# Low parts of 28 more weight units by an adding transfer onto ScalarE's negated rounding

**Profiler page.** The page is one execution under the profiler, slowest core; times in us unless marked ns, Lnnn a source line. Parts: engine busy times, 40 slices in busy tenths (PEclk is TensorE's granted clock), DMA queues, the critical chain, the costliest instruction groups (busy, mean ns, idle before and its releaser), DMA issues.

```text
span 2927.2 us, 38035 instructions
## 1 busy us (share of the span) xinstructions
PE 2855.3 (98%) x13848; PEld 2361.8 (81%) x13848; DVE 1706.5 (58%) x2553; ACT 1120.6 (38%) x1685; POOL 263.2 (9%) x301
## 2 busy tenths in 40 slices
PE   7999999999999999999999999999999999999998
PEld 6888888888888888878888887688888875888887
DVE  5554535885588665654454568565444576553445
ACT  4332334563456432223332345443232346432222
POOL 1000000000000100001000011124511110200001
PEclk9999999999999999999999999999999999999999
DMA  4322232222222233332322366213332310233332
GB/s 151 101 87 89 90 108 80 65 65 78 81 65 65 73 108 95 100 95 86 91 96 86 93 159 137 58 58 123 94 101 86 107 60 22 66 94 101 97 95 89
DMA packets 73422, 263.11 MB, mean 90 GB/s; under 512 B 8144, under 2 KB 10192, under 8 KB 72656
## 3 DMA queue, kind: packets, MB, share of 16 engines
q1 hardware_dynamic: 68112, 241.89, 27.2%
q0 software_dynamic: 3168, 11.54, 2.1%
q10 hardware_dynamic: 2016, 7.96, 0.8%
HBM read 259.26 MB, written 2.10 MB: 89 GB/s over the span
## 4 chain that ended last, share of the span: by engine, by line
PE 87%; DVE 5%; issue 3%; ACT 3%; POOL 1%; DMA 0%; DVEq 0%; ACTq 0%; POOLq 0%
PE ps L323 18%; PE ps L325 18%; PE ps L324 18%; PE ps L594 2%; PE ps L595 2%; PE ps L596 2%; PE ps L902 2%; PE ps L816 2%; PE ps L818 1%; PE ps L817 1%; ACT w_high L278 1%; DVE w_low L285 1%; PE ps L617 1%; PE ps L1446 1%; PE ps L1448 1%
## 5 line engine op out<-in xcount | busy, mean ns | idle before, releaser
L285 DVE TENSOR_TENSOR w_low<-raw,w_high 128x1024 fp32r<-128x1024 f32 x435 | 539.6, 1246 | 417.8 <-ACT w_high L278 411.3
L323 PE MATMUL ps<-h_high,w_high 128*128 128x512 f32 x1872 | 736.6, 393 | 3.4 <-DVE arena L1032 1.7
L325 PE MATMUL ps<-h_high,w_low 128*128 128x512 f32 x1872 | 729.4, 390 | 0.0
L324 PE MATMUL ps<-h_low,w_high 128*128 128x512 f32 x1872 | 729.2, 390 | 0.0
L278 ACT ACTIVATE w_high<-raw 128x1024 fp32r<-128x1024 f32 x456 | 477.8, 1051 | 447.0 <-PE ps L325 204.3
L323 PEld LDWEIGHTS ps<-h_high,w_high 128*128 128x128 f32 x1872 | 352.0, 188 | 75.2 <-DVE arena L1032 2.5
L325 PEld LDWEIGHTS ps<-h_high,w_low 128*128 128x128 f32 x1872 | 351.6, 188 | 73.8
L324 PEld LDWEIGHTS ps<-h_low,w_high 128*128 128x128 f32 x1872 | 352.0, 188 | 70.1
L323 PE MATMUL ps<-y_high,w_high 128*128 128x512 f32 x640 | 250.4, 391 | 0.4
L324 PE MATMUL ps<-y_low,w_high 128*128 128x512 f32 x640 | 249.1, 389 | 0.0
L325 PE MATMUL ps<-y_high,w_low 128*128 128x512 f32 x640 | 249.0, 389 | 0.0
(11 more groups left out here) (466 smaller groups left out, 4585.1 us busy)
## 6 DMA issues: line engine op xcount, KB each, us to landing
raw<-stream SPq DMA_DIRECT2D x456, 512.0 KB, 3.6
w_low<-stream POOLq DMA_DIRECT2D x21, 512.0 KB, 7.5
table<-tables_in ACTq DMA_DIRECT2D x5, 1088.0 KB, 6.6
x<-x_in ACTq DMA_DIRECT2D x8, 256.0 KB, 8.3
x_out<-x SPq DMA_DIRECT2D x16, 128.0 KB, 1.7
const<-const_in SPq DMA_DIRECT2D x1, 673.0 KB, 8.1
arena<-ssm_in POOLq DMA_DIRECT2D x1, 512.0 KB, 5.8
params<-params_in ACTq DMA_DIRECT2D x1, 287.0 KB, 6.8
```

The source lines that it names most:

```text
L285: nc.vector.tensor_tensor(w_low[:, u.slot], raw[:, u.raw], w_high[:, u.slot].bitcast(F32), ALU.subtract).then_inc(weights_low, 1)
L323: nc.tensor.matmul(bank, wh, high[:, k], start=k == 0, stop=False)
L324: nc.tensor.matmul(bank, wh, low[:, k], start=False, stop=False)
L325: mm = nc.tensor.matmul(bank, wl, high[:, k], start=False, stop=k == tiles - 1)
```

**Timings so far.**

| what | value |
|---|---|
| time, median of 3 (range) | 2931.73 us (2930.93 to 2931.81) |
| the profiled execution | 2928.99 us, span 2927.2 us |
| busy of the span: PE, PEld, DVE, ACT, POOL | 98%, 81%, 58%, 38%, 9% |
| roundings to `w_high` (L278) | 456, 1051 ns each |
| differences to `w_low` (L285) | 435, 1246 ns each |
| adding transfers `w_low<-stream` | 21, 512 KB each |
| 2400 to 2500 us (stage o): busy PE, DVE, ACT | 91.5, 65.5, 56.6 us |
| last matmul with `w_low` of stage o's tail (L1176) starts at | 2540.6 us |

**Task.**

```python
def swiglu(h, w_gate, w_up, w_down):
    return (jax.nn.silu(h @ w_gate) * (h @ w_up)) @ w_down

def sandwich(x, g_pre, g_post, fn):
    return x + rmsnorm(fn(rmsnorm(x, g_pre)), g_post)

def even_mixer(t, ...):                                   # stage e
    proj = t @ w_in
    y_a = diff_attention(proj[..., :3 * DIFF_WIDTH], ...)
    y_b = conformer_conv(proj[..., 3 * DIFF_WIDTH:], ...)
    return jnp.concatenate([y_a, y_b], axis=-1) @ w_out

def odd_mixer(t, ...):                                    # stage o
    proj = t @ w_in
    y_c = s5_ssm(proj[..., :o1], ...)
    y_d = mla_attention(proj[..., o1:o2], proj[..., o2:o3], proj[..., o3:], ...)
    return jnp.concatenate([y_c, y_d], axis=-1) @ w_out

def layer0(h):
    h = sandwich(h, l0_mix_pre, l0_mix_post, lambda t: even_mixer(t, ...))
    return sandwich(h, l0_ffn_pre, l0_ffn_post, lambda t: swiglu(t, l0_w_gate, l0_w_up, l0_w_down))   # f0

def layer1(h):
    h = sandwich(h, l1_mix_pre, l1_mix_post, lambda t: odd_mixer(t, ...))
    return sandwich(h, l1_ffn_pre, l1_ffn_post, lambda t: swiglu(t, l1_w_gate, l1_w_up, l1_w_down))   # f1

x = first_block(x, ...)                                   # stages a0, b, c, a1
return second_block(x, ...)                               # layer0, then layer1
```

**Patch.** A list `ADDED` names the units whose low part comes by an adding transfer: as before the units 3 to 23 of stage e's count, and now 24 to 31 (the rest of e's tail and the first four units of f0), and 4 to 23 of o's count (o from its fifth unit on, and the first four units of f1). `split_high` writes the negated rounding for them, `split_low` leaves them out, the products wait for the transfer as well, and GpSimd issues the transfers, in the tails between the additions of the norm. The load of `ssm_in` joins the same count. Two semaphores alternate over the transfers, and each transfer waits for the one two before it.

```diff
@@ -276,44 +276,57 @@
             if u.first >= SLOTS:
                 act.wait_ge(units_done, u.count(1 - SLOTS))
             nc.scalar.activation(w_high[:, u.slot], raw[:, u.raw], ACT.Copy).then_inc(weights_high, 1)
+            if added(u):
+                split_negative(act, u)
 
         def split_low(dve, u):
 
             if u.loop is None and u.first >= total:
                 return
+            if added(u):
+                return
+            if u.loop is None and u.first - 1 in ADDED_AT:
+                dve.wait_ge(weights_low, u.first)
             dve.wait_ge(weights_high, u.count(1))
             nc.vector.tensor_tensor(w_low[:, u.slot], raw[:, u.raw], w_high[:, u.slot].bitcast(F32),
                                     ALU.subtract).then_inc(weights_low, 1)
 
-        E_ADD_FROM, E_ADD_TO = FIRST["e"] + AHEAD, FIRST["e"] + 20 + AHEAD
-        low_total = 16 * len([q for q in range(E_ADD_FROM, E_ADD_TO + 1) if q % 2 == 0])
+        TAILS = {name: FIRST[name] + n for name, n in (("e", E_UNITS - 8), ("o", O_UNITS - 8))}
+        ADDED = ([FIRST["e"] + n + AHEAD for n in range(E_UNITS + 1)] + ["ssm"] + [FIRST["o"] + n + AHEAD for n in range(1, O_UNITS + 1)])
+        ADDED_AT = {first: n for n, first in enumerate(ADDED)}
+
+        def added(u):
+
+            return u.loop is None and u.first in ADDED_AT
 
         def split_negative(act, u):
 
-            if u.first == E_ADD_FROM:
-                act.wait_ge(weights_low, E_ADD_FROM)
+            if u.first - 1 not in ADDED_AT:
+                act.wait_ge(weights_low, u.first)
             nc.scalar.activation(w_low[:, u.slot], raw[:, u.raw], ACT.Copy, scale=-1.0).then_inc(weights_low, 1)
 
-        def low_before(n):
-
-            return 16 * len([q for q in range(E_ADD_FROM, n) if q % 2 == n % 2])
-
-        def add_low(pool, u):
-
-            pool.wait_ge(weights_low, u.first + 1)
-            if low_before(u.first) > 0:
-                pool.wait_ge(low_added[u.first % 2], low_before(u.first))
-            nc.gpsimd.dma_start(w_low[:, u.slot], stream[u.first], accum_op=ALU.add).then_inc(low_added[u.first % 2], 16)
-
-        def low_landed(pe, u):
-
-            if E_ADD_FROM <= u.first <= E_ADD_TO:
-                pe.wait_ge(low_added[u.first % 2], low_before(u.first) + 16)
+        def before_added(pool, n):
+
+            if n >= 2:
+                pool.wait_ge(low_added[n % 2], 16 * (n // 2))
+
+        def add_low(pool, first):
+
+            n = ADDED_AT[first]
+            pool.wait_ge(weights_low, first + 1)
+            before_added(pool, n)
+            nc.gpsimd.dma_start(w_low[:, first % SLOTS], stream[first], accum_op=ALU.add).then_inc(low_added[n % 2], 16)
+
+        def low_ready(pe, u):
+
+            pe.wait_ge(weights_low, u.count(1))
+            if added(u):
+                pe.wait_ge(low_added[ADDED_AT[u.first] % 2], 16 * (ADDED_AT[u.first] // 2 + 1))
 
         def product(pe, u, bank, high, low, ready=None, tiles=KD, mid=None, begun=0):
 
 
-            pe.wait_ge(weights_low, u.count(1))
+            low_ready(pe, u)
             for k in range(begun, tiles):
                 if mid is not None and k == tiles // 2:
                     mid()
@@ -350,19 +363,30 @@
                     pool.wait_ge(norm_gathered, GATHERED[r] + m - 1)
                 nc.gpsimd.tensor_tensor(root[:], root[:], (sq, ssq)[m % 2][:], ALU.add).then_inc(norm_gathered, 1)
 
-        def half_gather(pool, r):
-
+        def half_gather(pool, r, first=None, begun=0):
+
+            def add(n):
+                if first is not None and first + n + AHEAD in ADDED_AT:
+                    add_low(pool, first + n + AHEAD)
+
+            if begun == 0:
+                add(0)
             for m in range(1, 4):
+                add(m)
                 pool.wait_ge(norm_squared, SQUARED[r] + m + 1)
                 if m > 1:
                     pool.wait_ge(norm_gathered, GATHERED[r] + m - 1)
                 nc.gpsimd.tensor_tensor(root[:], root[:], (sq, ssq)[m % 2][:], ALU.add).then_inc(norm_gathered, 1)
+            add(4)
             for hf in range(2):
                 for q in range(3):
+                    if hf == 1:
+                        add(5 + q)
                     pool.wait_ge(norm_squared, SQUARED[r] + 4 + 4 * hf + q + 1)
                     pool.wait_ge(norm_gathered, GATHERED[r] + 3 + 3 * hf + q)
                     nc.gpsimd.tensor_tensor(half_of(root[:], hf), half_of(root[:], hf), half_of((sq, ssq)[q % 2][:], hf),
                                             ALU.add).then_inc(norm_gathered, 1)
+            add(8)
 
         def column_sums(buffer, n, classes=False):
 
@@ -1182,7 +1206,7 @@
                 product(pe, Unit(first + j), ps[:, banks[j]], y_high, y_low, (y_low_done, y_base) if j == 0 else None, tiles,
                         begun=begun)
             for q in range(4):
-                pe.wait_ge(weights_low, Unit(first + 4 + q).count(1))
+                low_ready(pe, Unit(first + 4 + q))
                 if q < 2:
                     pe.wait_ge(out_free, 8 * o + (3 if begun else 5 + q))
                 else:
@@ -1767,8 +1791,7 @@
                 for m in range(4):
                     u = Unit(first + len(E_PLAN) + m)
                     if k == 0:
-                        pe.wait_ge(weights_low, u.count(1))
-                        low_landed(pe, u)
+                        low_ready(pe, u)
                         if m == 0:
                             pe.wait_ge(e_exp, 2 * (E_BLOCKS - 1))
                         if m == 2:
@@ -1918,7 +1940,6 @@
                 at, kind, n = e_unit(slot)
                 if at is not None and slot % 2 == 0:
                     split_high(act, Unit(first + at + AHEAD))
-                    split_negative(act, Unit(first + at + AHEAD))
                 if slot == 1:
                     norm_root(act, R_PRE["e"])
                 if slot == 3:
@@ -2140,7 +2160,6 @@
             low(E_Y_HEAD[3])
             for m in range(CONV_TILES):
                 low(E_Y_CONV + m)
-            dve.wait_ge(weights_low, E_ADD_TO + 1)
             tail_vector(dve, "e", o, first + len(E_PLAN), e_yacc, True, split=1, banks=E_OUT_BANKS)
 
         def e_gpsimd(pool):
@@ -2837,7 +2856,8 @@
 
             pool.wait_ge(o_prepared, 1)
             pool.wait_ge(post_added, 2 * KD * (P_NO["e"] + 1))
-            pool.dma_start(o_raw, ssm_in).then_inc(low_added[0], 16)
+            before_added(pool, ADDED_AT["ssm"])
+            pool.dma_start(o_raw, ssm_in).then_inc(low_added[ADDED_AT["ssm"] % 2], 16)
             for c in range(2):
                 counted(nc.gpsimd.memset(o_e[:, c, :, 0:1], float(1 - c)))
             for g in range(O_SUPER):
@@ -3092,8 +3112,11 @@
                     e_gpsimd(pool)
                 if name == "f0":
                     o_made(pool)
+                if name == "o":
+                    for n in range(1, O_OUT):
+                        add_low(pool, FIRST["o"] + n + AHEAD)
                 if name in P_NO:
-                    half_gather(pool, r)
+                    half_gather(pool, r, TAILS.get(name), 1 if name == "e" else 0)
                     if not last:
                         norm_gather(pool, r + 1)
                 else:
...
```

More of the change, by code:

```diff
@@ L1977, in e_scalar @@
                     split_high(act, Unit(first + len(E_PLAN) + AHEAD))
-                    split_negative(act, Unit(first + len(E_PLAN) + AHEAD))
                 if slot in (45, 47):
@@ L2150, in e_gpsimd @@
                 if at is not None and slot % 2 == 0:
-                    add_low(pool, Unit(FIRST["e"] + at + AHEAD))
+                    add_low(pool, FIRST["e"] + at + AHEAD)
                 if slot == 41:
-                    add_low(pool, Unit(FIRST["e"] + len(E_PLAN) + AHEAD))
+                    add_low(pool, FIRST["e"] + len(E_PLAN) + AHEAD)
                 if slot == 4:
@@ L2919, in o_made_tensor @@
             if part == 0:
-                pe.wait_ge(low_added[0], low_total + 16)
+                pe.wait_ge(low_added[ADDED_AT["ssm"] % 2], 16 * (ADDED_AT["ssm"] // 2 + 1))
                 for g in range(O_SUPER):
```

**Effect.** Slower: a run takes 1.1% more time than it did.

The changed kernel takes 2961.05 us (median of 4, 2954.79 to 2962.75) beside 2931.33 us for the kernel before: 1.0108 times, 95% interval 1.0096 to 1.012. The forecast was 2941, between 2933 and 2951. The direction was right, the size 9.7 us instead of the measured 29.7.

The account below looks back on a forecast made before the run. TensorE, busy 98% of the span, was taken as the bound. Two passages into feed-forward heads at 4 to 6 us each gave plus 10 us, the exchange inside stage o zero: 2941 us, between 2933 and 2951.

Parts of the forecast that it names:

- A unit is split three products ahead, and there a transfer fits.: In stages e and o, outside the passages to f0 and f1, the lead was taken to cover a transfer, without loss.
- The head starts late, because it needs units 0, 1 and 2 at its first k.: At e to f0 and o to f1, waiting for the first units' transfers was to cost 4 to 6 us per passage.
- 7.4 us from the times of a single transfer: At o to f1, unit 2 landing near 2550.2 instead of 2542.84 delays the head's loop by about 7.4 us, before deductions.
- up to 2: At o to f1, ScalarE may reach unit 2 up to 2 us earlier because VectorE scales sooner.
- the 3.7 us of waits: At the passage o to f1, TensorE was read as already waiting 3.7 us in the kernel before.
- The exchange inside stage o counts zero.: In stage o, VectorE dropping 20 x 1.23 us and ScalarE taking 20 x 1.05 us nets zero, plus or minus 3 us.
- VectorE's relief: At the passages, VectorE without its differences scales sooner, up to 2 us; in the strongest counter-case it removes 6 us of waits.
- The clock.: A longer gap at the passages may lower TensorE's granted clock; given no size, only included in the range's upper part.

**Why the size of the loss was missed though its direction was right.**

The change lengthens the kernel by 29.7 us (1.0108, interval 1.0096 to 1.012). Its main cause is that a low part from an adding transfer arrives too late wherever a weight slot comes free shortly before its next product. With the 28 new transfers and the waits for them left out, and ScalarE's second roundings kept, the kernel took 2930.75 us, 2.5 above before.

Five stretches hold 31.3 us of the loss, measured in the profiled executions: e's tail, the head of f0, the start of o (from f0's tail to o's first softmax), the rest of o with its tail, and the head of f1. Below is what the exchange of VectorE's work for ScalarE's does there without any transfer, against the kernel before, and what the transfers add to that, whole or cut to 32 of 1024 columns, in us:

| stretch | exchange alone | full transfer on top | 32 of 1024 columns on top |
|---|---|---|---|
| e's tail | -1.6 | +7.1 | 0.0 |
| head f0 | -1.1 | +8.8 | +2.9 |
| start of o | +5.1 | +0.3 | -0.4 |
| rest of o, with its tail | +2.4 | +3.8 | +0.1 |
| head f1 | -3.5 | +10.0 | +5.2 |
| sum | +1.3 | +30.0 | +7.9 |

The forecast had 10 us, all of them in the two heads. Of the 21 us that it missed, the transfers outside the heads make 11, the exchange outside the heads 6, and the two heads 4.

**"A unit is split three products ahead, and there a transfer fits."** This step failed. The forecast counted 0 us for e's tail and for all of stage o; they took 5.5, 5.4 and 6.2 us more, 17 of the 31. By the table the transfers make 11 of these 17 us, in the two tails, and the exchange makes 6. Three products ahead is three products only in number. In the middle of stage e, where 21 such transfers had fit, they were issued every 8.0 us in the mean (20 steps in 160.7 us); in e's tail the first products are half done beforehand, and the roundings followed each other every 3.5 to 3.7 us. There a unit takes 1.6 us of the sixteen DMA engines to load and 2.8 us to add, 4.4 us together. The engines were 88% busy from 1925 to 1945 us, where they had been 24%, and a plain load that ScalarE needs took 8.0 us instead of the median 3.6 and kept it waiting 4.18 us. In o's tail the last four units are first used for half of the columns only, so the lead is three half products; one wait there was 2.39 us. With half of every new transfer left out, the kernel took 2940.33 us, and e's tail fell from 37.14 to 32.76 us; with 32 of 1024 columns left it was as short as without transfers. In the tails it is the bytes.

**The head starts late, because it needs units 0, 1 and 2 at its first k.** The mechanism was right: the head of f1 waited 0.59, 5.20 and 2.67 us at exactly these units. With the eight head units back on VectorE alone the kernel took 2945.69 us, and the two heads were 14.2 us shorter than in the changed kernel. The term was mis-sized, 4 to 6 us forecast for each and 7.7 and 6.5 measured. The forecast's first figure, 7.4 us from the times of a single transfer, would have been close; most of what it took off again didn't come. ScalarE rounded unit 2 7.70 us behind unit 0 instead of 8.65, so it was sooner by 1 us of the "up to 2". But the transfers of units 1 and 2 were then issued 3.0 us apart and took 8.4 and 9.0 us to land instead of the median 7.5. Also the 3.7 us of waits that the forecast read at this passage belonged to two passages; at o to f1 it was 1.3.

**The exchange inside stage o counts zero.** This step failed too, by more than its margin of 3 us. Without any transfer the start of o is 5.1 us longer and its rest 2.4 us, with ScalarE busy 11.9 of 14 us there instead of 8.8, in front of copies that TensorE waits for. So the exchange is not neutral where TensorE waits for ScalarE. In the changed kernel the same stretch shows a wait of 5.63 us for a transfer instead, and is only 0.3 us longer: the late transfer hides behind what the second roundings cost anyway. (The forecast counted 20 units inside stage o; 16 are, and four are those of f1's head.) Without transfers this isn't seen in the total, since VectorE's relief gives 6.1 us back in e's tail and the heads. That relief was in the forecast, with up to 2 us a passage; without transfers the heads were 1.1 and 3.5 us shorter. With the full transfers none of it reached the end, because the transfer is what ends last.

**The clock.** The forecast gave it no term of its own and put it in the upper part of the range. It belongs to the likely case: of the 31.3 us, TensorE is idle in 21.8 and 9.5 are the same matmuls at a lower granted clock. After the 2.39 us wait in o's tail TensorE's matmuls of 256 columns started every 0.21 us instead of every 0.12 for about 3.1 us. The windows of the changed kernel there (us, busy time and instructions of each engine, granted clock, DMA share, GB/s):

```profile
2552.00:2554.00 2.00, 2.00 (x11) 2.00 (x11) 0.00 (x0) 0.00 (x0) 0.00 (x0) 0.52 0.00 0
2554.00:2556.00 2.00, 2.00 (x19) 2.00 (x18) 0.42 (x1) 0.35 (x1) 0.00 (x0) 1.00 0.00 0
```

That is the lower of the two levels, 1.2 GHz, and then 2.4 again: 11 matmuls in 2 us and then 19. Fifteen starts at 0.21 instead of 0.12 us cost 1.3 us on top of 2.39 us of wait. At head f0's waits and behind them, 1960 to 1970 and 1970 to 1980 us, the clock was 0.67 and 0.65, where the kernel before had 0.83 in the lowest of three windows of 10 us around its own wait. Head f1 had 0.67 already before (2541 to 2551 us) and 0.50 after (2574 to 2584). Even with 32 columns a transfer, 3.7 of the 5.2 us that the transfers add to head f1 are busy time at the lower clock.

What stays open: the time of o's tail isn't split between the late transfers and their traffic by a run of its own, and the head's part that stays at 32 columns (2.9 and 5.2 us) isn't split between issue, landing and the order of GpSimd's queue, in which an addition waits for the one two before it. No run has the transfers without the second roundings, so what the start of o would have cost by the transfers alone isn't known.

**What to carry to other kernels.**

Moving work from a compute engine to a transfer can pay only where the lead in microseconds, not in units, exceeds the whole chain: rounding, issue and landing. It needn't pay even there: seven such transfers in o's attention, where there was room, left the kernel at 2931.27 us, 2.2 above before. Check the lead at every seam, tails with halved or begun products and heads that want several units at once, and add up the DMA engines' time for one unit against the cadence of its products there. An exchange between two side engines that looks neutral in the mean has to be weighed where each of them is in the chain. And a wait of TensorE costs more than its own length when the granted clock is low behind it: here 9.5 us on top of 21.8.

**What the runs showed of the hardware.**

An adding transfer of 512 KB from HBM onto SBUF takes 2.8 us of all sixteen DMA engines, a plain load of the same size 1.6 us, both in the stretch of e's tail and head f0 of the changed kernel, where they run beside each other. Without transfers beside it, in the same stretch of the kernel before, the load took 1.7 us (21.1% of 65 us over 8 loads). So the adding transfer takes about 1.7 times the engines' time for the same bytes read from HBM. Landing from issue was 7.2 us in the median for 512 KB, 5.3 for 256 KB and 3.7 for 16 KB in that stretch. A plain load beside the 512 KB transfers landed in 5.2 us in the median instead of 3.6.

The Trainium skill, on the page "DMA: Bandwidth & Descriptors", section "Anatomy of one DMA — SWDGE (gpsimd) path", fits one transfer as about 2.0 us fixed plus the bytes at 436 GB/s. That would be an estimated 3.2 us for 512 KB; the trace's 3.6 us for the plain loads, which run on the other kind of queue, is near it, and the adding transfers' 7.2 us are well above it, as are their 3.7 us at 16 KB, for which the fit would give an estimated 2.0. Here the measurement decides.
